# Gate/up matrices of experts 6 to 30 as one transfer of 4 MB in runs of 32 KB

### Which function is being tuned?

```python
def expert(acc, inp):
    wgu, wd, g = inp                     # (1024, 1024), (512, 1024)
    a, u = jnp.split(t @ wgu, 2, axis=-1)
    y = (jax.nn.silu(a) * u) @ wd
    return acc + g[:, None].astype(y.dtype) * y, None

out, _ = lax.scan(expert, jnp.zeros_like(t), (w_gu, w_down, gates.T))
```

### What was edited?

Partition p now holds the eight rows 8p to 8p+7 of the gate/up matrix, 32 KB that lie together in memory; a single unit takes 16 KB of each such run. For experts 6 to 30 both units come in one transfer with one semaphore, issued after `up_done`. Experts 0 to 5 and 31 keep single units. The gain and the scaled rows follow the new order of features.

```diff
-        gu_v = [expert_w_gu[l].rearrange("e (i p k) n -> p e i (k n)", i=2, p=P) for l in range(2)]
+        gu_v = [expert_w_gu[l].rearrange("e (p k) n -> p e (k n)", p=P) for l in range(2)]
...
-            return gu_v[l][:, bass.ds(e, 1), i, :] if i < 2 else dn_v[l][:, bass.ds(e, 1), :]
+            return gu_v[l][:, bass.ds(e, 1), 4096 * i:4096 * (i + 1)] if i < 2 else dn_v[l][:, bass.ds(e, 1), :]
...
+        PAIRED = range(6, NE - 1)
...
-            used[(u + ROT[0]) % NS] += u not in IN_SPARE
+            used[(u + ROT[0]) % NS] += u not in IN_SPARE and not (u % 3 == 1 and u // 3 in PAIRED)
...
-                sp.dma_start(ffn_gain[:, l, :].rearrange("p (i k) -> p i k", i=2),
-                             ffn_norm_g[l].rearrange("(i p k) -> p i k", i=2, p=P)).then_inc(router_landed, 16)
+                sp.dma_start(ffn_gain[:, l, :], ffn_norm_g[l].rearrange("(p k) -> p k", p=P)).then_inc(router_landed, 16)
...
+            def pair(l, e, j):
+                s = unit_slot(l, j, 0)
+                sp.dma_start(ring[:, s:s + 2, :].rearrange("p (e s) n -> p e (s n)", e=1), gu_v[l][:, bass.ds(e, 1), :]).then_inc(landed[s], 16)
...
                 with sp.Fori(0, NE // 3 - 2) as g:
                     for j in range(3):
-                        for i in range(3):
-                            sp.wait_ge(freed[i], g * 3 + (3 + j + 1))
-                            expert_unit(l, g * 3 + (6 + j), j, i)
-                for e in range(NE - NE % 3, NE):
-                    for i in range(3 if e < NE - 1 else 2):
-                        sp.wait_ge(freed[i], e - 2)
-                        expert_unit(l, e, e % 3, i)
+                        sp.wait_ge(freed[1], g * 3 + (3 + j + 1))
+                        pair(l, g * 3 + (6 + j), j)
+                        sp.wait_ge(freed[2], g * 3 + (3 + j + 1))
+                        expert_unit(l, g * 3 + (6 + j), j, 2)
+                sp.wait_ge(freed[1], NE - 4)
+                pair(l, NE - 2, (NE - 2) % 3)
+                sp.wait_ge(freed[2], NE - 4)
+                expert_unit(l, NE - 2, (NE - 2) % 3, 2)
+                for i in range(2):
+                    sp.wait_ge(freed[i], NE - 3)
+                    expert_unit(l, NE - 1, (NE - 1) % 3, i)
...
-                    wb, wait_b = second or home(j, 1, third)
+                    wb, wait_b = second or home(j, 1, second_third)
...
-                    af(XN[:, t, :].rearrange("c (i k p) -> c i k p", i=2, k=4), H[:, t, :].rearrange("c (i p k) -> c i k p", i=2, k=4),
+                    af(XN[:, t, :].rearrange("c (k p) -> c k p", k=KC), H[:, t, :].rearrange("c (p k) -> c k p", k=KC),
```

More of the change, by code:

```diff
@@ L425, in expert_layer @@
                         sp.wait_ge(logits_psum, l + 1)
-                        sp.dma_start(WK3[:, :], gu_v[l][:, 3, 0, 0:2048]).then_inc(refill_landed, 16)
+                        sp.dma_start(WK3[:, :], gu_v[l][:, 3, 0:2048]).then_inc(refill_landed, 16)
                     for s_, v_ in first_waits.get((e, i), ()):
@@ L435, in expert_layer @@
                 sp.wait_ge(first_part, l + 1)
-                sp.dma_start(ring[:, s, 0:2048], gu_v[l][:, 3, 0, 2048:4096]).then_inc(landed[s], 16)
+                sp.dma_start(ring[:, s, 0:2048], gu_v[l][:, 3, 2048:4096]).then_inc(landed[s], 16)
                 for i in range(1, 3):
@@ L950, in spare_home, with begin, step @@
                     return spare[i - 1][:, :].rearrange("p (k n) -> p k n", k=4), (spare_landed[i - 1], 16 * (l + 1))
-                def begin(j, e, third, second=None, between=None, part=None, parted=False):
+                def begin(j, e, third, second=None, between=None, part=None, parted=False, second_third=1):
                     wa, wait_a = home(j, 0, third)
-                    wb, wait_b = second or home(j, 1, third)
+                    wb, wait_b = second or home(j, 1, second_third)
                     up(ss, XE[j], wa, wb, wait_a, wait_b, e + 1, between, part, parted)
-                def step(j, e, third, last=False, next2=True, before_last=False, refilled=False, third_unit=None, next_second=None):
+                def step(j, e, third, last=False, next2=True, before_last=False, refilled=False, first_homes=False, third_unit=None, next_second=None):
                     turn(es, ss, GD, e + 1)
@@ L970, in step @@
                     if before_last:
-                        begin((j + 1) % GRP, e + 1, third + (1 if j == GRP - 1 else 0), next_second, between=between)
+                        begin((j + 1) % GRP, e + 1, third + (1 if j == GRP - 1 else 0), next_second, between=between, second_third=2)
                         return
                     if not last:
-                        begin((j + 1) % GRP, e + 1, third + (1 if j == GRP - 1 else 0), next_second, parted=refilled)
+                        begin((j + 1) % GRP, e + 1, third + (1 if j == GRP - 1 else 0), next_second, parted=refilled,
+                              second_third=0 if first_homes else 1)
                     if next2:
@@ L982, in expert_layer @@
                 keep_clocked(8)
-                begin(0, 0, 0, between=lambda: fetch(1, 1), part=first_part)
+                begin(0, 0, 0, between=lambda: fetch(1, 1), part=first_part, second_third=0)
                 turn_rows(ss, 2)
@@ L987, in expert_layer @@
                 most = pe.value_load(busiest_i[0:1, 0:1], min_val=0, max_val=S)
-                step(0, 0, 0)
+                step(0, 0, 0, first_homes=True)
                 step(1, 1, 0, next_second=spare_home(1))
```

### What does the profiler show before the change?

The page is one execution under the profiler, slowest core; times in us unless marked ns, Lnnn a source line. Parts: engine busy times, 40 slices in busy tenths (PEclk is TensorE's granted clock), DMA queues, the critical chain, the costliest instruction groups (busy, mean ns, idle before and its releaser), DMA issues.

```text
span 1144.0 us, 23535 instructions
## 1 busy us (share of the span) xinstructions
PE 882.4 (77%) x10284; PEld 547.3 (48%) x10284; DVE 286.6 (25%) x625; ACT 241.8 (21%) x469; POOL 76.1 (7%) x143
## 2 busy tenths in 40 slices
PE   7999999866676576667689999996666666766665
PEld 6988865433333243333369887553333333333332
DVE  4664541111001011111158854211111110101011
ACT  5765331100000000000056653110000000000001
POOL 1112000000000000000001020000000000000000
PEclk9999999989889898998999999998998988989888
DMA  9864989999999999999996489999999999999997
GB/s 355 276 238 169 368 356 429 426 429 429 429 428 429 427 424 430 429 427 428 428 382 245 149 325 393 421 426 429 429 428 429 429 430 427 429 429 429 427 429 297
DMA packets 52546, 444.22 MB, mean 388 GB/s; under 512 B 8922, under 2 KB 11156, under 8 KB 27668
## 3 DMA queue, kind: packets, MB, share of 16 engines
q1 hardware_dynamic: 52384, 443.51, 93.7%
q10 hardware_dynamic: 116, 0.03, 0.0%
HBM read 442.48 MB, written 1.05 MB: 388 GB/s over the span
## 4 chain that ended last, share of the span: by engine, by line
DMA 60%; PE 35%; DVE 2%; issue 1%; ACT 1%; SPq 0%; POOL 0%; POOLq 0%; DVEq 0%
DMA ring<-in_expert_w_gu_dram 52%; PE PS L683 17%; PE PS L882 8%; DMA ring<-in_expert_w_down_dram 7%; PE PS L906 2%; PE PS L918 2%; PE PS L860 2%; PE PS L662 1%; PE PS L867 1%; PE PS L731 0%; PE PS L894 0%; PE PS L733 0%; DMA H<-in_x_dram 0%; PE PS L629 0%; PE PS L1076 0%
## 5 line engine op out<-in xcount | busy, mean ns | idle before, releaser
L882 PE MATMUL PS<-ring,WK 128*32 128x256 f32 x4000 | 288.1, 439 | 222.3 <-DMA ring<-in_expert_w_gu_dram 222.0
L882 PEld LDWEIGHTS PS<-ring,WK 128*32 128x32 f32 x4000 | 142.2, 123 | 354.1 <-DMA ring<-in_expert_w_gu_dram 177.7
L1827 DVE TENSOR_TENSOR WK<-WK,PS 128x128 f32<-128x128 f32 x64 | 18.4, 287 | 673.9 <-ACT WK L1419 673.9
L906 PE MATMUL PS<-ring,HG 128*32 128x256 f32 x1984 | 120.1, 380 | 2.9 <-DVE HG L1829 1.8
L1419 ACT ACTIVATE WK<-PS 128x128 f32<-128x128 f32 x64 | 17.8, 278 | 486.1 <-PE PS L882 485.9
L918 PE MATMUL PS<-WK 32*128 32x256 f32 x1024 | 96.6, 448 | 6.7 <-ACT WK L1423 1.0
L543 POOL TENSOR_TENSOR WK<-WK,rw 128x256 f32<-128x256 f32 x64 | 39.5, 617 | 792.8 <-PE PS L894 774.6
L906 PEld LDWEIGHTS PS<-ring,HG 128*32 128x32 f32 x1984 | 63.2, 110 | 48.7 <-DMA ring<-in_expert_w_down_dram 8.6
L683 PE MATMUL PS<-WK_rounded,ring_rounded 128*128 128x256 f32 x304 | 73.0, 284 | 0.0
L860 PE MATMUL PS<-XN,WK 128*32 128x256 f32 x1024 | 70.2, 392 | 0.9 <-DVE WK L1838 0.8
L1623 DVE TENSOR_TENSOR ring_rounded<-ring,ring_rounded 128x2048 fp32r<-128x2048 f32 x26 | 59.5, 2290 | 35.9 <-ACT ring_rounded L1285 35.8
(11 more groups left out here) (262 smaller groups left out, 806.1 us busy)
## 6 DMA issues: line engine op xcount, KB each, us to landing
ring<-in_expert_w_gu_dram SPq DMA_DIRECT2D x124, 2048.0 KB, 40.7
ring<-in_expert_w_down_dram SPq DMA_DIRECT2D x60, 2048.0 KB, 40.3
ring<-in_a_w_in_dram SPq DMA_DIRECT2D x7, 2048.0 KB, 18.7
ring<-in_w_kv_dram SPq DMA_DIRECT2D x3, 2048.0 KB, 20.1
ring<-in_a_w_out_dram SPq DMA_DIRECT2D x2, 2048.0 KB, 13.6
spare<-in_expert_w_gu_dram SPq DMA_DIRECT2D x2, 2048.0 KB, 12.8
spare<-in_expert_w_down_dram SPq DMA_DIRECT2D x2, 2048.0 KB, 11.4
ring<-in_b_w_q_dram SPq DMA_DIRECT2D x2, 2048.0 KB, 17.1
```

Of the source, the lines that this page charges most:

```text
L882: last = mm(PS[CAP * q:CAP * (q + 1), B_GU, 0:2 * FL].rearrange("p (a f) -> p a f", a=2), xe[:, k % 2, k // 2, :], cw[:, :, q, :], start=( ...
L906: last = mm(PS[CAP * q:CAP * (q + 1), B_Y, 0:YL], HG[:, c * CAP:(c + 1) * CAP], w[:, c, q * YL:(q + 1) * YL], start=(c == 0), stop=(c == L ...
L1827: vt(HH, HS, PS[:, B_GU, FL:2 * FL], ALU.mult).then_inc(ss.multiplied, 1)
```

### How long did it take before?

| | |
|---|---|
| time, median of 3 | 1148.25 us |
| the profiled execution's own time | 1145.78 us |
| its span | 1144.0 us |
| TensorE busy | 882.4 us (77%) |
| VectorE / ScalarE / GpSimd busy | 286.6 / 241.8 / 76.1 us |
| moved | 444.22 MB, mean 388 GB/s |
| chain of waits: DMA / TensorE | 60% / 35% |
| chain of waits: gate/up transfers into the ring | 52% |

### What was predicted before the run?

The prediction took the transfers to bound the expert layers; 50 pairs saving 0.076 us each made 3.8 us, of which about 3.3 were taken off, giving 1145.0 us, 8 times in 10 between 1142.3 and 1149.2.

### Faster or slower?

The edit hardly moved the run time (-0.39%).

| | before | after |
|---|---|---|
| time, median of 5 | 1148.25 us (1146.25 to 1149.87) | 1143.79 us (1142.16 to 1144.28) |
| ratio | | 0.9961, 95% interval 0.9949 to 0.9972 |
| the profiled execution, time and span | 1145.78, 1144.0 us | 1143.92, 1142.2 us |
| TensorE busy | 882.4 us | 901.7 us |
| TensorE's mean granted clock | 0.935 | 0.903 |

The kernel became 4.5 us faster; by the interval, 3.2 to 5.9 us.

What follows compares the result with a forecast made beforehand.

Steps and rivals of the forecast that it cites:

- the transfers bound the kernel in the expert layers: Expert layers: DMA engines full from 300 us at 428 GB/s, TensorE busy 66 of 100 us; a step repeats every 44.05 us.
- The price of a run: Transfers on full engines: each run costs 9.5 ns, so a 32 KB run saves 9.5 ns in 1225.
- The sum: The 50 pairs: eight runs saved per engine and pair make 0.076 us, 3.8 us in all.
- That allowance: Expert transfers: about 3.3 us taken off instead of 3.8, in case the gap from 435 to 428 is partly the memory's.
- a later issue drains nothing: Expert layers: a pair issued about 2 us later leaves the engines full, as eight or more 2 MB units stand queued.
- TensorE has slack for a product in one piece: Expert layers: a product may start only when 4 MB are there, as TensorE idles a third of the time.
- the strongest way to a slower time: Expert transfers: rows 32 KB apart lower the rate from 428 to 426 GB/s, costing 2.5 us and ending at 1150.7 us.

### Why was the prediction right, and what in it was off?

The main cause of the 4.5 us is the length of the runs. A run is what one partition receives from one stretch of memory. In the expert layers the DMA engines are full, and each run costs an engine about 9.7 ns beside its bytes. Three experts in runs of 16 KB (72 runs for an engine) took 44.05 us; with gate/up in runs of 32 KB (48) they took 43.82 us, and with gate/up in runs of 8 KB (120) 44.52 us. The two steps give 0.23 / 24 = 9.6 ns and 0.47 / 48 = 9.8 ns for a run. Each of the 50 pairs (both gate/up halves of an expert in one transfer of 4 MB) has eight runs fewer for each engine, which makes 50 x 8 x 9.7 ns = 3.9 us, within the interval of 3.2 to 5.9 us. The packets' own times point the same way: by their medians over a whole trace, one of 8 KB took 312 ns, one of 16 KB 613 ns and one of 32 KB 1215 ns, so two short ones took 11 ns more than one of twice the length. Packets overlap a little (the share was 1.01), so the price is taken from the periods.

- **That the transfers bound the kernel in the expert layers** was right. With the change the engines stayed full in layer 1 (share 1.00 over 300 us), the rate rose from 428 to 431 GB/s, and the time followed.
- **The price of a run, forecast at 9.5 ns**, came from a line through two stretches that differed in pitch as well, 2 KB runs at 386 GB/s and 16 KB runs at 428. Nearly the same price held between 8 and 32 KB. The Trainium skill's page "DMA: Bandwidth & Descriptors", section "Measured (HBM→SBUF, 128 partitions, SWDGE, issued from GpSimd)", puts the floor of a 4 KB transfer, issued from GpSimd, at about 10.5 ns for each packet; the 9.6 to 9.8 ns of these runs, issued from SyncE and 8 to 32 KB long, come close. That both are the same cost isn't shown.
- **The sum** was 3.8 us, which the periods confirm (3.9 us), and then 3.3 us were forecast, in case the gap from 435 GB/s (the line without any runs) to the 428 measured was partly the memory's own. That allowance is the term that was mis-sized: the periods paid back the full 0.076 us for each pair, so nothing was to be taken off. Taking all 72 runs at 9.8 ns out of the period of 44.05 us leaves 43.34 us for 18.87 MB, 435 GB/s. That is an estimate from the two steps above, carried on to no runs at all, and it leaves no part of the gap to the memory. The Trainium skill's page "DMA: Bandwidth & Descriptors", section "Where 436 GB/s comes from", derives 435.2 GB/s from the ports of SBUF; the estimate agrees with it.
- **That a later issue drains nothing** was right in the steady part: a transfer is now issued after 64 matmuls instead of 32 and lands 38.2 us later, and the engines never emptied (share 1.00). The delay was forecast at about 2 us; the time from a landing to the next issue grew by 3.4 to 4.3 us, as 64 matmuls took 5.4 to 6.3 us there, part of them at the lower clock, where the last 32 had taken 1.98 us. Where layer 0 opens, the two kernels with pairs in one transfer were some 0.5 us later than the two with single units, for which the forecast had no term.
- **That TensorE has slack for a product in one piece** was right, but the step left out that the clock would change. The mean granted clock fell from 0.91 to 0.85 over 300 us of layer 1, as TensorE spent more of them at 1.2 GHz and less at 2.4 GHz, and it was busy 212 us instead of 202. Between 905 and 953 us the clock fell while TensorE waited for a pair or just behind such a wait of 3 to 6 us, with no product of a first half in between. That costs nothing while TensorE is idle for 88 of the 300 us.
- **What the forecast named as the strongest way to a slower time**, that rows 32 KB apart cost the memory some rate, didn't come: with that layout and single units the period was 44.05 us and the ratio 0.9996 (0.9988 to 1.0005).
- **Fewer completions** weren't in the forecast's sum, and rightly: with pairs in runs of 16 KB the period stayed at 44.05 to 44.08 us and the time at 1147.21 us against 1148.09 (ratio 0.9979 to 1.0001), and 32 KB runs in as many transfers as before kept the whole gain (43.82 us, 1143.73 us). The Trainium skill says in "DMA: Bandwidth & Descriptors", section "Anatomy of one DMA — SWDGE (gpsimd) path", that the write of the semaphore leaves a bubble of about a cycle on trn2; by that rule, written for transfers issued from GpSimd, three fewer would not show, and with these issued from SyncE they didn't.

What stays open: in the traces the openings of the layers differ by up to 1 us between these kernels and executions, and the profiled executions before and after lie 1.8 us apart and not 4.5. So the difference between the 3.9 us worked out and the 4.5 us timed can't be given to anything, and whether pairing costs something where a layer opens isn't settled.

### What carries over to other kernels?

Where full DMA engines set the time, count the runs on each engine and price them at about 10 ns, as measured here between 8 and 32 KB: that is 1.6% of a 16 KB run and 0.8% of a 32 KB run, and it is bought by an order of rows that puts more of them together in a partition, with no larger transfer needed: two of 2 MB, to the even and to the odd partitions, kept the whole gain. With a queue eight transfers of 2 MB deep, as here, fewer and larger transfers gave nothing by themselves. Read such a gain from the period of the steady part, which repeated here to some 0.03 us, and not from two spans: 23 executions of the kernel before lay between 1146.06 and 1152.02 us, further apart than the gain.

### What did the runs show of the hardware beside this?

- **Transfers to 64 neighbouring partitions ran at about half the rate.** Gate/up as two transfers of 2 MB, to partitions 0 to 63 and 64 to 127, made the kernel take 1924.8 us, with engines that counted as full at 228 to 233 GB/s. A packet of 32 KB took 2504 ns there (median) where it took 1215 ns with all 128 partitions in a transfer; by the first, 16 engines move 209 GB/s, an estimate. The 16 KB packets of the down matrix, whose transfers still went to all 128 partitions, were slower too: 879 ns instead of 613. An expert took 29.2 us (its products began at 391.29 and, four experts on, at 508.25 us). The same transfers to the even and the odd partitions ran at the full rate (1143.73 us). So neither 64 partitions nor 2 MB nor two transfers are the matter, but which partitions. The Trainium skill's page "SBUF — State Buffer", section "Door 1: The DMA port swizzle (why `[64,N]` ≈ `[32,N]`)", says that the rate depends on how many of 16 ports the partitions reach, and that 0 to 63 reach eight; half of its 435 GB/s would be 218, an estimate from that page, and the 209 from the packets come close. That a busy share of 1.00 can go with about half the rate is worth remembering when a page of the profile is read.
- **With more runs the issue itself waits.** With gate/up in runs of 8 KB, SyncE's transfers, 0.33 us to issue in layer 1 of the kernel before, took up to 6.9 us each, and those of gate/up landed 36.6 us after the issue began instead of 41.8 (medians from 760 to 1080 us). Two of them in its timeline (start us, us, engine, line, operation):

```profile
781.80 5.95 SPq L419 DMA_DIRECT2D ring<-in_expert_w_down_dram  x1
...
794.80 6.89 SPq L419 DMA_DIRECT2D ring<-in_expert_w_down_dram  x1
```

The chain of waits of that kernel puts a third of the span on this issuing, which would mislead: the engines stayed full (share 1.01), and the period grew by the 0.47 us of 48 more runs.
